# Turning x at the layer boundaries: 128-row transposes become two 64-row identity products on the row halves of the array

### Which function is being tuned?

```python
for layer in range(2):                                   # first block
    mix = even_mixer(x, ...) if layer % 2 == 0 else odd_mixer(x, ...)   # x @ w_in, mixers, @ w_out
    x = layer_norm(ALPHA * x + mix, g, b)
    x = layer_norm(ALPHA * x + swiglu(x, w_in, w_out), g, b)
h = x
for l in range(2):                                       # second block
    h = h + rmsnorm(hybrid_mixer(rmsnorm(h, g0[l]), ...), g1[l])
    h = h + rmsnorm(swiglu_2(rmsnorm(h, g2[l]), ...), g3[l])
```

### What does the change do?

Each block of x is turned as two products: the rows 0 to 63 (tokens) of the block with the 64x64 identity on the upper half of the array, the rows 64 to 127 on the lower half. The result of each is 128 partitions by 64 columns, and the two go to different PSUM banks. `turn_x` issues 16 products instead of 8. For tile 0 four banks are used, half of each: the piece i, which is raised to ACT and DVE, is again the blocks 4i to 4i+3. For tile 1 only `tb[0]` and `tb[1]` are used, full: bank r holds the row half r of all eight blocks, so the piece i is now 64 tokens of all blocks, and ACT, like PE's first unit of tile 1, waits for more than before. In the diff the first `x_split` is that of ACT, the second that of DVE.

```diff
+GROUP = P // 2
+        def x_block(t, k, r):
+            if t == 0:
+                return tb[:, 2 * (k // 4) + r, GROUP * (k % 4):GROUP * (k % 4 + 1)]
+            return tb[:, r, GROUP * k:GROUP * (k + 1)]
+        def x_piece(t, i):
+            if t == 0:
+                return tb[:, 2 * i:2 * i + 2, 0:4 * GROUP].rearrange("p r (b j) -> p b r j", b=4)
+            return tb[:, i, :].rearrange("p (b j) -> p b j", b=KD)
+        def turned_piece(tile, t, i):
+            if t == 0:
+                return tile[:, 4 * i:4 * i + 4, 0:P].rearrange("p b (r j) -> p b r j", r=2)
+            return tile[:, :, P + GROUP * i:P + GROUP * (i + 1)]
...
                             if c == 0 and q % 2 == 0:
-                                pe.wait_ge(x_low.sem, x_low.at(kk, 2 * t + q // 2))
+                                pe.wait_ge(x_low.sem, x_low.at(kk, q // 2 if t == 0 else 3))
...
             def turn_x(kk, t):
                 src = nbuf[:, :] if pre[kk - 1] else x[:, t, :]
-                for h in range(2):
-                    pe.wait_ge(x_ready.sem, x_ready.at(kk - 1, 2 * t + h))
-                    for b in range(4):
-                        tr = nc.tensor.transpose(tb[:, h, P * b:P * (b + 1)],
-                                                 src[:, CH * h + P * b:CH * h + P * (b + 1)], ident)
-                    tr.then_inc(x_turned.sem, 1)
+                for k in range(KD):
+                    if k % 4 == 0:
+                        pe.wait_ge(x_ready.sem, x_ready.at(kk - 1, 2 * t + k // 4))
+                    for r in range(2):
+                        group = slice(GROUP * r, GROUP * (r + 1))
+                        tr = nc.tensor.transpose(x_block(t, k, r), src[group, P * k:P * (k + 1)], ident[group, group])
+                    if k % 4 == 3:
+                        tr.then_inc(x_turned.sem, 1)
...
             def x_split(kk, t):
-                for h in range(2):
-                    act.wait_ge(x_turned.sem, x_turned.at(kk, 2 * t + h))
-                    nc.scalar.activation(a_hi[:, 4 * h:4 * h + 4, P * t:P * (t + 1)],
-                                         tb[:, h, :].rearrange("p (b n) -> p b n", b=4), ACT.Copy).then_inc(x_high.sem, 1)
+                for i in range(2):
+                    act.wait_ge(x_turned.sem, x_turned.at(kk, i if t == 0 else 3))
+                    nc.scalar.activation(turned_piece(a_hi, t, i), x_piece(t, i), ACT.Copy).then_inc(x_high.sem, 1)
...
             def x_split(kk, t):
-                for h in range(2):
-                    dve.wait_ge(x_high.sem, x_high.at(kk, 2 * t + h))
-                    part = slice(4 * h, 4 * h + 4), slice(P * t, P * (t + 1))
-                    V.tensor_tensor(a_lo[:, part[0], part[1]], tb[:, h, :].rearrange("p (b n) -> p b n", b=4),
-                                    a_hi[:, part[0], part[1]].bitcast(F32), ALU.subtract).then_inc(x_low.sem, 1)
+                for i in range(2):
+                    dve.wait_ge(x_high.sem, x_high.at(kk, 2 * t + i))
+                    V.tensor_tensor(turned_piece(a_lo, t, i), x_piece(t, i), turned_piece(a_hi, t, i).bitcast(F32),
+                                    ALU.subtract).then_inc(x_low.sem, 1)
```

### Where does the old version spend its time?

How to read it: one execution, slowest core, us unless ns; L and a number is a source line. 1 busy time by engine, 2 the same in 40 slices (tenths; PEclk the granted TensorE clock), 3 DMA queues, 4 the chain that set the end, 5 groups by cost and what they waited for, 6 DMA issues and landing times.

```text
span 1158.5 us, 18451 instructions
## 1 busy us (share of the span) xinstructions
PE 1146.8 (99%) x6866; PEld 944.7 (82%) x6866; DVE 780.3 (67%) x1150; ACT 600.3 (52%) x889; POOL 46.4 (4%) x82
## 2 busy tenths in 40 slices
PE   9999999999999999999999999999999999999998
PEld 7987888888868888888777888888887778888886
DVE  6798655558897866555778777656466877765641
ACT  5455544525964554442556665445356666654530
POOL 0120000000001000000100100000010011000000
PEclk9999999999999999999999999999999999999999
DMA  9756877655724687765564169766548414877650
GB/s 331 233 186 213 270 220 215 210 157 180 250 85 146 220 261 217 219 212 158 168 232 158 34 191 296 219 214 218 164 151 275 157 56 145 273 224 218 211 172 36
DMA packets 186440, 225.83 MB, mean 195 GB/s; under 512 B 15953, under 2 KB 130297, under 8 KB 186368
## 3 DMA queue, kind: packets, MB, share of 16 engines
q1 hardware_dynamic: 181040, 213.00, 58.1%
q10 hardware_dynamic: 5040, 11.64, 3.0%
q0 software_dynamic: 288, 0.23, 0.2%
HBM read 212.22 MB, written 1.06 MB: 184 GB/s over the span
## 4 chain that ended last, share of the span: by engine, by line
PE 49%; DVE 2%; issue 0%; ACT 0%; POOL 0%; POOLq 0%; DVEq 0%; ACTq 0%
PE ps L611 15%; PE ps L613 14%; PE ps L612 14%; DVE w_lo L1628 1%; PE ps L993 1%; PE ps L803 1%; PE ps L1076 1%; PE ps L1051 1%; PE ps L811 0%; PE ps L1023 0%; PE ps L818 0%; PE ps L1043 0%; PE ps L1040 0%; DVE nbuf L1951 0%; PE ps L1022 0%
## 5 line engine op out<-in xcount | busy, mean ns | idle before, releaser
L1628 DVE TENSOR_TENSOR w_lo<-raw,w_hi 128x1024 fp32r<-128x1024 f32 x377 | 445.7, 1216 | 116.1 <-ACT w_hi L1227 112.7
L1227 ACT ACTIVATE w_hi<-raw 128x1024 fp32r<-128x1024 f32 x377 | 382.7, 1055 | 153.0 <-DMA raw<-w_down 33.6
L611 PE MATMUL ps<-w_hi,a_hi 128*128 128x512 f32 x991 | 390.1, 394 | 2.0 <-DVE w_lo L1628 1.1
L613 PE MATMUL ps<-w_hi,a_lo 128*128 128x512 f32 x991 | 386.1, 390 | 0.0
L612 PE MATMUL ps<-w_lo,a_hi 128*128 128x512 f32 x991 | 385.9, 389 | 0.0
L611 PEld LDWEIGHTS ps<-w_hi,a_hi 128*128 128x128 f32 x991 | 186.0, 188 | 42.8 <-DVE w_lo L1628 2.1
L613 PEld LDWEIGHTS ps<-w_hi,a_lo 128*128 128x128 f32 x991 | 186.0, 188 | 39.3
L612 PEld LDWEIGHTS ps<-w_lo,a_hi 128*128 128x128 f32 x991 | 186.1, 188 | 37.4
L611 PE MATMUL ps<-w_hi,h_hi 128*128 128x512 f32 x480 | 188.1, 392 | 0.4 <-DVE h_lo L2121 0.4
L613 PE MATMUL ps<-w_hi,h_lo 128*128 128x512 f32 x480 | 186.9, 389 | 0.0
L612 PE MATMUL ps<-w_lo,h_hi 128*128 128x512 f32 x480 | 186.8, 389 | 0.0
(11 more groups left out here) (222 smaller groups left out, 794.7 us busy)
## 6 DMA issues: line engine op xcount, KB each, us to landing
raw<-ffn_w_in SPq DMA_DIRECT2D x176, 256.0 KB, 4.0
raw<-w_in SPq DMA_DIRECT2D x96, 256.0 KB, 3.7
raw<-ffn_w_out SPq DMA_DIRECT2D x88, 256.0 KB, 3.1
raw<-w_gate SPq DMA_DIRECT2D x88, 256.0 KB, 3.2
raw<-w_up SPq DMA_DIRECT2D x88, 256.0 KB, 4.0
raw<-w_down SPq DMA_DIRECT2D x88, 256.0 KB, 3.3
moved<-turned SPq DMA_DIRECT2D x176, 64.0 KB, 2.6
raw<-od_w_in SPq DMA_DIRECT2D x40, 256.0 KB, 3.8
```

Of the source, the lines that this page charges most:

```text
L611: nc.tensor.matmul(ps[:, bank, :], hi, wh, start=first, stop=False)
L613: return nc.tensor.matmul(ps[:, bank, :], lo, wh, start=False, stop=last)
L1227: nc.scalar.activation(w_hi[:, v.slot, :], raw[:, v.slot, :], ACT.Copy).then_inc(w_high, 1)
L1628: V.tensor_tensor(w_lo[:, v.slot, :], raw[:, v.slot, :], w_hi[:, v.slot, :].bitcast(F32), ALU.subtract).then_inc(w_low, 1)
```

### How long did it take before?

| | |
|---|---|
| median of the runs | 1160.93 us |
| the profiled execution, its own time | 1160.38 us |
| its span, first to last instruction | 1158.5 us |
| PE busy | 1146.8 us (99%) |
| DVE busy | 780.3 us (67%) |
| ACT busy | 600.3 us (52%) |
| mean granted TensorE clock | 0.999 |

### What was predicted before the run?

PE, busy 99% of the span, was taken to bound the kernel. Stalls of +3.8 us and gains of -0.5 us made +3.3 on 1160.38, so 1163.7; a median 0.55 higher gave 1164.2 us, range 1161.7 to 1168.5.

### Faster or slower?

Change in run time: +0.35%.

| | before | after |
|---|---|---|
| median of 7 runs each | 1160.59 us (1159.90 to 1161.18) | 1164.69 us (1163.98 to 1164.99) |
| the profiled execution | 1160.38 us | 1164.29 us |
| its span | 1158.5 us | 1162.5 us |
| mean granted TensorE clock | 0.999 | 0.999 |

The ratio is 1.0035 (1.0026 to 1.0045): slower by 4.1 us. The forecast was 1164.2 us.

The account below looks back on a forecast made before the run.

Parts of the forecast that it names:

- The turn: On PE, turning one tile of x by eight pairs of half products: 0.81 us instead of 0.88, gain 0.07 us.
- shape, alternation and surroundings are the same: Reason for costing PE's group of half transposes like line 993's group, 0.81 us; only the transposing was said to differ.
- Tile 0: First tile of x: same pieces, splits start no later; seven turns of -0.07, -0.5 us.
- Tile 1: Second tile of x: PE's first unit waits for both DVE splits; 5 x 0.62 + 0.69 = +3.8 us.
- The sum: Whole kernel: 3.8 - 0.5 = +3.3 us, so 1163.7 us for the profiled execution, 1164.2 us for a median.
- Halves that don't overlap: Rival: row halves of a transpose don't run side by side on PE, 1.32 us a turn; +9.8, 1170.7 us; 13%.
- Given back later: Rival: PE's later waits on lines 1040, 611, 1076, 1051, 1.6 us together, shrink; +1.7, 1162.6 us; 10%.
- A free switch: Rival: changing the array to halves and back costs turns nothing, without the 0.31 us; +0.8, 1161.7 us; 5%.
- Faster: Rival: no stall on the second tile of x, needing ACT and DVE done 0.6 us sooner; 4%.

Follow-up runs that it names:

- the eights: Changed kernel with all eight upper row halves of a turn first, then all eight lower, behind a wait for both halves of x: 1169.05 against 1160.47 us.
- the fours: Changed kernel, but of every four blocks first the four upper row halves, then the four lower, instead of alternating: 1165.37 against 1160.55 us.

### Why was the prediction right?

- **What bounds.** That PE's own time is the kernel's held: DVE's and ACT's busy times did not move, and what is lost in front of one pass is on the path each time. The list of waits was read as single waits of a few tenths; its longest entries, 1.3, 1.1 (two waits), 0.9 and 0.7 us, are not in the earlier trace rows. None of them shrank, so nothing hung on it.
- **The turn.** The group starts 0.32 us behind the pass before it, as said. It lasts 0.71 us, not 0.68, so a turn costs 0.85 us, not 0.81: the gain of 0.07 a turn was 0.03 to 0.04. The step that was off is "shape, alternation and surroundings are the same". The products of line 993 load 64 columns as stationary operand (64*64 in the earlier trace rows), these 128 (64*128). And line 993's sixteen records are not sixteen products. A product of lines 978 and 993 leaves two records, a transpose one: line 978 issues four products in each of the two hybrid layers and has 16 records (shortest/median/longest ns, first and last start):

```profile
L978 PE MATMUL ps<-g_x x16: 272/272/373, 592.8 to 892.9; 64*128 64x128 f32 x16
```

So the two records of the earlier trace rows may be those of one product; that halves run side by side is shown by the turns of after, whose sixteen records take 0.71 us where the eights need 1.02. That 0.81 came so near to 0.85 is in part luck. Which of the differences makes the 0.04 no run separates.

- **The rule on weight loads.** The Trainium skill, "TensorE: Matmul & The Clock Gate", section "LDWEIGHTS (loading the stationary operand)", gives columns divided by 1.2, in ns; the prediction's estimate from it was a turn of 1.17 us. This trace does not agree either: eight pairs of loads of 128 columns fit in a turn of 0.85.
- **Tile 0.** No stall in any of seven turns, and halves in tile 0 alone can't be told from before. Held, with -0.25 instead of -0.5 us.
- **Tile 1.** The chain held link by link. From the last pass before the turn (kk = 3) the last product ends after 1.03 us (1.00 predicted), ACT starts after 1.08 (1.04), DVE starts 0.63 later (0.63) and needs 1.29 (1.29), PE's second pass starts after 3.40 (3.35). The loss against before is 3.40 - (382.62 - 379.89) = 0.67 us where 0.62 was predicted, and for kk = 4 (568.11 - 563.28) - (566.12 - 562.03) = 0.74 where 0.69 was; the last pass before that turn started at 562.03 in the timeline of before. Of the 0.05, 0.03 is the longer group; PE's first pass comes 0.10 us after the split instead of 0.05, the pass behind it 0.30 after that instead of 0.34; that these two nearly cancel is luck.
- **The sum.** kk = 3 stood for five turns, and it is near the low end of them: read in the same way from the timelines of before and after, kk = 2 to 7 lose 0.69, 0.67, 0.74, 0.68, 0.70 and 0.67 us. With tile 0 that is 4.15 - 0.25 = +3.9 us where +3.3 was predicted; the span grew by 4.0 and the medians by 4.1. The forecast of 1164.2 stood on a median of 1160.93 before, which came out as 1160.59 over seven runs, so the time was missed by 0.5 us and the difference by 0.8.
- **The rivals.** Halves that don't overlap: the turn of 0.85 us excludes it. Given back later: the four waits stand unchanged. A free switch: the group starts 0.32 us after the pass, 0.09 later than a transpose did. Faster: only versions that remove the wait come back to the time before. The chances of the three outcomes do not follow from the list: within 0.2% adds up to 18% and faster to 4%, not 17 and 5.
- **What I had said the profile would show** was right but for a name: the new entry on line 630 is there six times at up to 0.5 us, but under "issue", not under the a_lo of DVE.

Shown by runs: that the waits alone make a loss of this kind without any halves, and that other pieces or an earlier turn take nearly all of it away with the halves in place.

Where a turn's time goes can be read from starts. The record of one product in the turn is 0.22 us long, that of a whole transpose 0.27:

```profile
L824 PE MATMUL ps<-const,x x96: 221/223/272, 78.4 to 381.3; 64*128 64x64 f32 x96
```

For kk = 3 the last start of a turn comes 1.04 - 0.27 = 0.77 us after the first before the change, and 0.71 - 0.22 = 0.49 after it: 0.28 gained. The first start comes 0.32 us behind the pass instead of 0.23, and the third pass behind the turn comes 382.06 - (380.84 + 0.49) = 0.73 us after the last start instead of 381.46 - (380.12 + 0.77) = 0.57: 0.25 lost at the two ends, 0.03 gained in all. Argued only: that these ends are the change between the whole array and its halves.

### What carries over to other kernels?

When results are laid out anew, look first at which piece the next engine waits for: here a piece that covers a part of all blocks made PE wait for a whole chain of three engines, begun at the end of the turn, instead of for its first half, and that cost far more than the 0.03 to 0.04 us that a turn by halves saved. A wait that one unit of work would hide is mended by moving the turn up, as long as its own input is there. And a stretch of products on halves of the array pays at its two ends: here eight pairs gained 0.28 us and lost 0.25 there.

### What did the runs show of the hardware?

Two products on different row halves start within 0.02 us of each other even when three others of the first half stand between them in the program (the fours). With seven between (the eights), starts come singly up to the fifth, 0.06 us or more apart, before any pair is seen. The Trainium skill, "TensorE: Matmul & The Clock Gate", section "The mechanism", says that matmuls start and end strictly in program order. The starts of the fours don't fit that, since the first two products of one half start 0.11 us apart in the eights. The records don't name the half, so which product overtook is inferred from the starts.

The Trainium skill, "TensorEngine Tiling (Array Packing)", section "Key Properties", says that a change of tiling mode drains the engine. The trace agrees in part, with a price: the first half product starts 0.32 us after the last whole pass, where 0.23 is the step between passes, and some 0.35 us of a turn (an estimate, 0.85 - 8 x 0.063) lie at its two ends. It starts at 380.84, 0.07 us before the record of that pass ends (380.52 + 0.39), so that the engine is empty by then is not shown.
